# Decode attention over a paged cache, issued in pieces between the steps of three prompt tiles

## The chip, the cores and the metric

One Trainium2 chip, all 8 of its cores. Every core runs the same program on its own share of the batch: one prompt of 2048 positions and 16 decode sequences of 8 new positions. No core talks to another. The metric is the device time of the slowest core in microseconds (us). Five engines run side by side, each with its own instruction queue, in order: PE (TensorE, matmuls), ACT (ScalarE), DVE (VectorE), POOL (GpSimd) and SP, which here only issues transfers. Transfers are issued from SP's queue (q1 in the profile) or POOL's (q0, which here carries the transfers that convert f32 to bf16) and run on the core's 16 DMA engines.

## The reference

One decoder layer is applied to two sets of rows: the prompt (`x_prompt`, causal, no past) and the decode rows (`x_sample`, 8 new positions behind 2048 cached ones).

```python
h = rmsnorm(x, g_pre_mix) * (1 + sc1) + sh1
u_pool, q, k, v = jnp.split(h @ w_in, ...)           # 4 blocks of 512 columns
y_pool, pool_state = pool_mix(u_pool, pool_prefix, pos0, w_pool, pool_scale)
o = causal_attention(q, k_all, v_all, pos0, rel_bias, lam)   # two softmax maps per head, subtracted
o = rmsnorm(o, g_head) * (1.0 - lam_init)
x = x + gt1 * rmsnorm(concat([y_pool, o]) @ w_out, g_post_mix)
h2 = rmsnorm(x, g_pre_ffn) * (1 + sc2) + sh2
up, conv_state = causal_dwconv(h2 @ w_up, conv_prefix, conv_w, conv_b)   # width 3
f = (gelu(gate) * val) @ w_down
x = x + gt2 * rmsnorm(f, g_post_ffn)
```

For the decode rows `k_all` and `v_all` are 16 pages of 128 positions for each sequence, found through `page_table`, and then the 8 new rows. `pool_state` and `conv_state` of the decode rows come in and go out too. The two sets share the weights and nothing else.

## The kernel before

**Order.** `get_program` emits a prologue, then the decode rows as one tile of 128 columns (`run_tile(True, 0)`, called the sample tile), then four prompt tiles of 512 columns (`run_tile(False, t)`). Each `S.add(engine, fn, r, w)` appends to its engine's queue and works out from the named keys in `r` and `w` which semaphores to wait for; the engines' own order is the order of the calls. An ACT or DVE instruction that needs an earlier one of the same engine waits for its semaphore as well; PE does not wait for PE.

**Prologue.** Constants and the bias band `Mb`, then 12 blocks of the conditioning matrix, each converted by POOL's queue into one of two buffers (L248), multiplied (L254) and added to `modT` (L258).

**A tile** (sample or prompt) runs these stages: norm (L298 to L329); input projection in 12 chunks of 8 matmuls (L397) and V (L436 or L450); pooling mixer, with running sums on POOL (L475), one DVE operation (L480) and one matmul per group (L490); attention; norm of each head (L645); output projection in 8 chunks (L662); norms; the up projection in 44 chunks (L689); the down projection in 8 chunks of 22 matmuls (L729); norm; output. A chunk of the up projection is followed by a POOL copy of the two halo columns in (L692), an ACT copy out of PSUM (L693), a POOL copy of the new halo out (L695), an ACT scale (L697) and two DVE operations (L700, L703); every second chunk also by a gelu on ACT (L706). PSUM: `mm` two banks, `st` two, `accO`, `accL`, `ssp` and `misc` one each.

**Weights.** `load_w` gives 25 blocks of 1 MB to three buffers in turn. In the sample tile a block is read as f32 and converted by POOL's queue (L385), then stored as bf16 to `wscr` in DRAM by SP (L386, L388 loads it back); the prompt tiles load it from there.

**Prompt attention.** For each of 4 heads, 2 maps and each block of 128 keys: scores on PE (L527), exp on ACT, two matmuls on PE (L554, L556), with the scores two blocks ahead. K and V of the whole prompt stay in `KVb`, 16 blocks of 128 keys, of which tile t fills four.

**Sample attention** uses the same 16 blocks of `KVb` as a ring: for each of the 16 sequences 16 gathers on POOL's queue (L577, each 128 rows of 4 KB f32, stored as bf16), 8 score matmuls of 8 columns for each page (L584), two exps for each half, 40 matmuls of 16 or 64 columns for each half (L606, L608), and then the new rows (L618 to L640).

## Time and profile before

| | |
|---|---|
| median of 3 runs | 2869.05 us (2865.46 to 2884.89) |
| profiled execution | 2867.35 us, span of its slowest core (7) 2865.8 us |
| other cores' spans | 2796.0 to 2858.4 us |
| busy share of the span | PE 51%, weight loads 20%, DVE 32%, ACT 31%, POOL 18% |
| sample tile and prologue | 0 to 1014 us |
| prompt tiles 0 to 3 begin at | 1014, 1409, 1829 and 2294 us |

### The profile page before, as it was taken

What the parts mean: (1) busy time and instruction counts of PE and PEld (TensorE: products, weight loads), DVE (VectorE), ACT (ScalarE), POOL (GpSimd) and SP (SyncE); (2) the same over time, 40 slices, a digit from 0 to 9 for tenths busy, and PEclk for the clock granted to TensorE, in tenths of its full rate; (3) what the DMA queues carried; (4) which work ended last, traced back from release to release, by engine and by line L of the source; (5) the groups of instructions that cost most, each with busy time, mean ns of one, the idle gap of its engine ahead of it and who ended that gap; (6) DMA issues with size and microseconds to landing.
All of it is one profiled execution on the core that took longest, in us unless ns stands there. A gap on an engine that the chain in (4) does not pass through costs nothing.

```text
span 2865.8 us, 29055 instructions; the slowest of 8 cores (2796.0 to 2865.8 us)
## 1 busy us (share of the span) xinstructions
PE 1455.2 (51%) x8790; PEld 568.7 (20%) x8790; DVE 919.4 (32%) x1368; ACT 876.1 (31%) x1614; POOL 502.9 (18%) x794
## 2 busy tenths in 40 slices
PE   1231222222222344468468478369658657974926
PEld 1211212222221211123121123121123211111302
DVE  1110000000322025476215475313458222234821
ACT  0010000000222022366224365224347223433721
POOL 0032445554011001023010032010004001000410
PEclk9975555555556565679675689665579875556967
DMA  8989999999466931013420024320013331000383
GB/s 141 193 24 98 140 135 142 145 145 147 105 146 149 214 110 59 24 65 132 147 88 0 30 77 144 118 88 1 0 46 132 115 121 45 1 0 30 118 37 110
DMA packets 101260, 269.49 MB, mean 94 GB/s; under 512 B 31055, under 2 KB 34895, under 8 KB 80372
## 3 DMA queue, kind: packets, MB, share of 16 engines
q0 software_dynamic: 42336, 106.06, 25.2%
q1 hardware_dynamic: 58772, 161.59, 19.0%
q8 instruction: 74, 1.21, 0.2%
q14 instruction: 78, 0.64, 0.1%
HBM read 328.30 MB, written 45.35 MB: 130 GB/s over the span
## 4 chain that ended last, share of the span: by engine, by line
PE 32%; DMA 19%; issue 14%; DVE 13%; ACT 11%; POOL 8%; another core or an unknown queue 2%; ACTq 0%; POOLq 0%; DVEq 0%; SPq 0%
PE ps_mm L729 6%; DMA sb_KVb<-kvcache_l,sb_idx 5%; PE ps_st L527 4%; ACT sb_U L693 4%; PE ps_mm L397 3%; DVE sb_rstd L308 3%; DMA sb_wbuf<-w_up_l 3%; POOL sb_halo L695 3%; DMA sb_wbuf<-wscr 3%; PE ps_mm L554 2%; PE ps_mm L662 2%; POOL sb_U L692 2%; PE ps_accO L554 2%; DMA sb_wbuf<-w_ada_l 2%
## 5 line engine op out<-in xcount | busy, mean ns | idle before, releaser
L689 PE MATMUL ps_mm<-sb_hT,sb_wbuf 128*128 128x512 bf16 (+1 forms) x1760 | 375.4, 368 | 202.9 <-DMA sb_wbuf<-w_up_l 108.4
L695 POOL COPY sb_halo<-sb_U 128x2 f32<-128x2 f32 (+1 forms) x220 | 104.8, 476 | 1173.3 <-ACT sb_U L693 1173.3
L577 POOL DMA_INDIRECT sb_KVb<-kvcache_l,sb_idx x256 | 240.5, 939 | 270.5 <-PE ps_st L584 120.5
L729 PE MATMUL ps_mm<-sb_gT,sb_wbuf 128*128 128x512 bf16 (+1 forms) x880 | 193.4, 388 | 132.3 <-DMA sb_wbuf<-w_down_l 61.4
L689 PEld LDWEIGHTS ps_mm<-sb_hT,sb_wbuf 128*128 128x128 bf16 x1760 | 163.0, 107 | 415.4 <-issue 290.8
L300 PE MATMUL ps_ssp<-sb_sqb,sb_ones_b 128*128 128x512 bf16 (+1 forms) x116 | 54.7, 483 | 283.2 <-ACT sb_sqb L298 282.4
L700 DVE SCALAR_TENSOR_TENSOR sb_yv<-sb_U,sb_params,sb_yv 128x512 f32<-128x512 f32 (+1 forms) x220 | 147.2, 669 | 155.6 <-ACT sb_yv L697 155.1
L584 PE MATMUL ps_st<-sb_qT,sb_KVb 64*128 64x8 bf16 x2048 | 65.0, 167 | 236.0 <-issue 145.3
L693 ACT ACTIVATE sb_U<-ps_mm 128x512 f32<-128x512 f32 (+1 forms) x220 | 115.9, 527 | 187.9 <-PE ps_mm L689 125.5
L527 PE MATMUL ps_st<-sb_qT,sb_KVb 64*128 64x512 bf16 (+1 forms) x320 | 172.4, 541 | 0.0
L697 ACT ACTIVATE sb_yv<-sb_U,sb_params 128x512 f32<-128x512 f32 (+1 forms) x220 | 165.4, 752 | 21.1 <-ACT sb_U L693 0.7
L308 DVE RECIPROCAL sb_rstd<-sb_rstd 128x512 f32<-128x512 f32 (+1 forms) x32 | 88.1, 2752 | 223.1 <-ACT sb_rstd L304 223.1
L703 DVE SCALAR_TENSOR_TENSOR sb_yv<-sb_U,sb_params,sb_yv 128x512 f32<-128x512 f32 (+1 forms) x220 | 147.6, 671 | 23.3 <-DVE sb_yv L700 0.5
L534 DVE SCALAR_TENSOR_TENSOR sb_stg<-ps_st,sb_Mb 128x256 f32<-128x256 f32 (+1 forms) x152 | 55.9, 374 | 277.9 <-PE ps_st L527 257.4
L543 ACT ACTIVATE sb_pT<-ps_st 128x512 bf16<-128x512 f32 x168 | 100.0, 598 | 126.5 <-PE ps_st L527 125.7
L729 PEld LDWEIGHTS ps_mm<-sb_gT,sb_wbuf 128*128 128x128 bf16 x880 | 90.7, 112 | 230.9 <-issue 173.2
L397 PE MATMUL ps_mm<-sb_hT,sb_wbuf 128*128 128x512 bf16 (+1 forms) x480 | 100.3, 374 | 61.0 <-ACT sb_hT L320 48.5
L336 DVE RECIPROCAL sb_rstd<-sb_rstd 128x512 f32<-128x512 f32 x8 | 26.8, 3353 | 325.6 <-ACT sb_rstd L334 325.6
L596 DVE SCALAR_TENSOR_TENSOR sb_stg<-ps_st,sb_nb 128x32 f32<-128x32 f32 x32 | 6.1, 191 | 367.2 <-ACT sb_pTs L594 315.1
L475 POOL TENSOR_TENSOR sb_U<-sb_uT 128x526 f32<-128x526 f32 (+1 forms) x20 | 20.1, 1003 | 576.9 <-ACT sb_uT L411 381.3
L344 ACT ACTIVATE sb_mT<-ps_mm,sb_MG 128x512 f32<-128x512 f32 x64 | 44.0, 688 | 225.7 <-PE ps_mm L729 193.0
L298 ACT ACTIVATE sb_sqb<-sb_xT 128x512 bf16<-128x512 f32 (+1 forms) x80 | 43.7, 564 | 223.9 <-DMA sb_xT<-xT_p 100.8
(139 smaller groups left out, 2060.4 us busy)
## 6 DMA issues: line engine op xcount, KB each, us to landing
sb_wbuf<-wscr SPq DMA_DIRECT2D x100, 1024.0 KB, 5.1
wscr<-sb_wbuf SPq DMA_DIRECT2D x25, 1024.0 KB, 4.1
sb_wbuf<-w_ada_l POOLq DMA_DIRECT2D x12, 1024.0 KB
sb_wbuf<-w_up_l POOLq DMA_DIRECT2D x11, 1024.0 KB
sb_wbuf<-w_down_l POOLq DMA_DIRECT2D x8, 1024.0 KB
sb_xT<-xT_p SPq DMA_DIRECT2D x4, 2048.0 KB, 8.5
yT_p<-sb_xT SPq DMA_DIRECT2D x32, 256.0 KB, 2.7
sb_wbuf<-w_in_l POOLq DMA_DIRECT2D x4, 1024.0 KB
```

The source lines that it names most:

```text
L308: S.add("dve", lambda e: e.reciprocal(out=rstd[:, 0:Wt], in_=rstd[:, 0:Wt]), r=["rstd"], w=["rstd"])
L397: last = e.matmul(mm[b][:, 0:Wt], lhsT=wtile[:, kc, col:col + 128], rhs=hT[:, kc, 0:Wt], start=(kc == 0), stop=(kc == KC - 1))
L527: S.add("pe", lambda e: e.matmul(stp[sb_][:, col0:W], lhsT=KVb[c * 64:(c + 1) * 64, kb, h * 128:(h + 1) * 128], rhs=qT[c * 64:(c + 1) * 64 ...
L554: S.add("pe", lambda e: e.matmul(aO[:, col0:W], lhsT=KVb[:, kb, 512 + h * 128:512 + (h + 1) * 128], rhs=pT[pb][:, col0:W], start=(kb == 0) ...
L577: pool_dma(lambda e, n=n, ri=ri: e.indirect_dma_start(out=KVb[:, ri, :], out_offset=None, in_=kv_d, in_offset=bass.IndirectOffsetOnAxis(ap ...
L689: last = e.matmul(mm[b][:, 0:Wt], lhsT=wupv[:, pr, kc, a * 128:(a + 1) * 128], rhs=hT[:, kc, 0:Wt], start=(kc == 0), stop=(kc == KC - 1))
L693: S.add("act", lambda e, a=a, b=b, Uv=Uv: e.activation(out=Uv[:, a, :, 2:SL2], in_=seg(mm[b][:, 0:Wt]), func=AF.Copy), r=["mm%d" % b, "U%d ...
L695: S.add("pool", lambda e, ch=ch, a=a, Uv=Uv: e.tensor_copy(out=halo[:, ch, 0:nseg, :], in_=Uv[:, a, :, L:L + 2]), r=["U%d_%d" % (ub, a)], ...
L697: S.add("act", lambda e, ch=ch, a=a, Uv=Uv, Yv=Yv: e.activation(out=Yv[:, a, :, :], in_=Uv[:, a, :, 2:SL2], func=AF.Identity, scale=P("cw2 ...
L700: S.add("dve", lambda e, ch=ch, a=a, Uv=Uv, Yv=Yv: e.scalar_tensor_tensor(out=Yv[:, a, :, :], in0=Uv[:, a, :, 1:1 + L], scalar=P("cw1", 1, ...
L703: S.add("dve", lambda e, ch=ch, a=a, Uv=Uv, Yv=Yv: e.scalar_tensor_tensor(out=Yv[:, a, :, :], in0=Uv[:, a, :, 0:L], scalar=P("cw0", 1, ch) ...
L729: last = e.matmul(mm[b][:, 0:Wt], lhsT=wdv[:, i * 128:(i + 1) * 128], rhs=gT[:, i, 0:Wt], start=(i == 0), stop=(i == NFC - 1))
```

## The change

Three things are moved.

1. **Weights.** All 25 blocks are converted by POOL's queue from DRAM to DRAM (`conv_w`): four ahead of the 12 conditioning blocks, 21 behind them. `load_w` loads from `wscr` in every tile; the sample tile no longer converts or stores.
2. **The sample tile is cut in two.** Part A (norm, input projection, V, pooling mixer) comes first; its queries go to `qbd`, a block-diagonal layout in which one matmul of 16 columns gives both maps of a head; its V rows go through `vscr` in DRAM. Part B (head norms, output projection, up, down) comes after prompt tile 3.
3. **Sample attention becomes 80 units**: for each of 16 sequences four of four pages (`bg_pages`) and one for the new rows (`bg_final`). `bg_site` stands behind each chunk of the projections and each key block of the prompt attention, adds a credit, and emits a unit for each 7.0 of it. The credits are 1.7 for a chunk of input, V, output and up projection, 0.7 for a key block and 4.8 for a down chunk. By these all 80 units are issued in tiles 0 to 2: 25, 28 and 27. By stages tiles 0, 1 and 2 have 3, 4 and 4 units in the input projection and V, 4, 6 and 10 in the attention, 2 each in the output projection, 10, 11 and 10 in up, and 6, 5 and 1 in down. The pages are gathered into the four-block groups of `KVb` that the prompt does not use yet: three groups in tile 0, two in tile 1, one in tile 2; the gathers for a group are issued right behind the unit that used it last.

Besides, the halo copies of the up projection move from POOL to ACT.

```diff
+BG_US = 7.0
+    def conv_w(bid, src2d):
+        pool_dma(lambda e: e.dma_start(out=wscr[bid], in_=src2d), w=["wscr%d" % bid])
+    for blk in range(4):
+        conv_w(blk, w_in_d[blk].rearrange("p k c -> p (k c)"))
     S.add("act", lambda e: e.activation(out=cTs[:], in_=cT[:], func=AF.Silu), r=["cT"], w=["cTs"])
     for blk in range(12):
...
+    for blk in range(2):
+        conv_w(4 + blk, w_out_d[blk].rearrange("p k c -> p (k c)"))
+    for grp in range(11):
+        conv_w(6 + grp, w_up_d[grp].rearrange("p a k c -> p (a k c)"))
+    for blk in range(8):
+        conv_w(17 + blk, w_down_d[blk].rearrange("p k c -> p (k c)"))
+    def bg_gather(s, q, slot):
+        for p in range(4):
+            n = s * NPG + q * 4 + p
+            blk = slot * 4 + p
+            pool_dma(lambda e, n=n, blk=blk: e.indirect_dma_start(out=KVb[:, blk, :], out_offset=None, in_=kv_d,
+                     in_offset=bass.IndirectOffsetOnAxis(ap=idx[:, n:n + 1], axis=0)), r=["idx"], w=["kvb%d" % blk])
+    def bg_pages(s, q, slot):
+        pbuf = (q % 4) * 4
+        def sc(e):
+            for p in range(4):
+                blk = slot * 4 + p
+                for h in range(4):
+                    o = p * 64 + h * 16
+                    last = e.matmul(misc[:, o:o + 16], lhsT=KVb[:, blk, h * 128:(h + 1) * 128], rhs=qbd[:, h, s, :], start=True, stop=True,
+                                    skip_group_check=True)
+            return last
+        bkeys = ["kvb%d" % (slot * 4 + p) for p in range(4)]
+        S.add("pe", sc, r=bkeys + ["qbd"], w=["misc"])
+        nfar = 3 if q == 3 else 4
+        S.add("act", lambda e: e.activation(out=pTs[:, pbuf:pbuf + nfar, :], in_=misc[:, 0:nfar * 64].rearrange("p (g x) -> p g x", x=64),
+                                            func=AF.Exp, scale=0.125), r=["misc"], w=["pTs"])
+        if q == 3:
...
+        def pv(e):
+            for p in range(4):
+                blk = slot * 4 + p
+                for h in range(4):
+                    e.matmul(misc[:, 256 + h * 16:256 + (h + 1) * 16], lhsT=KVb[:, blk, 512 + h * 128:512 + (h + 1) * 128],
+                             rhs=pTs[:, pbuf + p, h * 16:(h + 1) * 16], start=(p == 0 and h == 0), stop=False, skip_group_check=True)
+                last = e.matmul(misc[:, 320:384], lhsT=ones_b[:, :], rhs=pTs[:, pbuf + p, :], start=False, stop=(p == 3), skip_group_check=True)
+            return last
+        S.add("pe", pv, r=bkeys + ["pTs", "ones_b"], w=["misc"])
+        if q == 0:
...
+            S.add("dve", lambda e: e.tensor_tensor(out=bgt[:, 256:384], in0=misc[:, 256:384], in1=bgt[:, 256:384], op=ALU.add),
+                  r=["misc", "bgacc"], w=["bgacc"])
+    def bg_final(s):
+        sp_dma(lambda e: e.dma_start(out=vnb[:, s % 2, :], in_=vscr[s]), r=["vscr%d" % s], w=["vnb%d" % (s % 2)])
...
+    def bg_begin(tile):
+        slots = {0: [1, 2, 3], 1: [2, 3], 2: [3]}.get(tile, [])
...
+    def bg_site(tile, cost=1.7):
+        if tile != bgsched["tile"] or not bgq:
+            return
+        bgstate["site"] += cost
+        while bgstate["site"] >= BG_US:
+            bgstate["site"] -= BG_US
+            if not bg_emit_one():
+                break
...
-            if samp:
-                pool_dma(lambda e, i=i: e.dma_start(out=wbuf[i][:], in_=dsrc), w=["wbuf%d" % i])
-                sp_dma(lambda e: e.dma_start(out=wscr[bid], in_=wflat), r=["wbuf%d" % i], w=["wscr%d" % bid])
-            else:
-                sp_dma(lambda e: e.dma_start(out=wflat, in_=wscr[bid]), r=["wscr%d" % bid], w=["wbuf%d" % i])
+            sp_dma(lambda e: e.dma_start(out=wflat, in_=wscr[bid]), r=["wscr%d" % bid], w=["wbuf%d" % i])
...
+                    S.add("dve", lambda e, b=b, s=s: e.tensor_copy(out=vnb[:, s % 2, :], in_=mm[b][0:8, :]), r=["mm%d" % b], w=["vnb%d" % (s % 2)])
+                    sp_dma(lambda e, s=s: e.dma_start(out=vscr[s], in_=vnb[:, s % 2, :]), r=["vnb%d" % (s % 2)], w=["vscr%d" % s])
...
+        if samp and part == "A":
+            build_bg_units()
             return
...
                     S.add("pe", f, r=["wbuf%d" % ui] + hkeys, w=["mm%d" % b])
-                    S.add("pool", lambda e, ch=ch, a=a, Uv=Uv: e.tensor_copy(out=Uv[:, a, :, 0:2], in_=halo[:, ch, 0:nseg, :]), r=["halo"], w=["U%d_%d" % (ub, a)])
+                    if not samp:
+                        bg_site(t)
+                    S.add("act", lambda e, ch=ch, a=a, Uv=Uv: e.activation(out=Uv[:, a, :, 0:2], in_=halo[:, ch, 0:nseg, :], func=AF.Copy), r=["halo"], w=["U%d_%d" % (ub, a)])
...
-        if STAGE >= 1:
-            run_tile(True, 0)
+        run_tile(True, 0, "A")
         for t in range(NT):
-            if STAGE >= 2 + t:
-                run_tile(False, t)
+            run_tile(False, t)
+        run_tile(True, 0, "B")
```

## Rows read from the trace of the kernel before

**Rows 1.** Windows: stretch, length, busy of PE PEld DVE ACT POOL, clock, DMA

```profile
0.00:106.00 106.00, 20.11 (x400) 14.06 (x400) 9.21 (x40) 6.51 (x14) 8.62 (x21) 1.00 0.89 149
106.00:194.00 88.00, 40.72 (x234) 18.86 (x234) 21.56 (x54) 16.90 (x39) 8.95 (x14) 0.83 0.67 105
194.00:724.00 530.00, 126.63 (x3537) 103.39 (x3537) 28.30 (x112) 36.65 (x130) 242.02 (x260) 0.50 0.99 132
768.00:931.00 163.00, 39.37 (x352) 34.83 (x350) 38.22 (x111) 39.90 (x111) 27.38 (x100) 0.57 0.60 142
931.00:1014.00 83.00, 21.89 (x184) 18.97 (x184) 7.45 (x26) 5.80 (x18) 2.63 (x5) 0.50 0.80 192
```

**Rows 2.** Windows, core 7: the four prompt tiles

```profile
1014.00:1409.00 395.00, 224.83 (x856) 81.22 (x856) 196.68 (x242) 159.55 (x262) 52.32 (x99) 0.73 0.24 83
1409.00:1829.00 420.00, 271.38 (x952) 88.23 (x952) 198.74 (x242) 180.01 (x302) 53.62 (x99) 0.72 0.22 78
1829.00:2294.00 465.00, 321.61 (x1048) 96.17 (x1048) 199.63 (x242) 199.52 (x334) 54.37 (x99) 0.70 0.20 70
2294.00:2866.00 572.00, 377.98 (x1144) 105.54 (x1144) 199.96 (x242) 218.55 (x366) 52.93 (x98) 0.65 0.25 57
```

**Rows 3.** Windows, tile 1: input projection, attention, output, up, down

```profile
1436.00:1460.00 24.00, 23.35 (x96) 9.74 (x96) 2.07 (x3) 6.91 (x12) 1.06 (x1) 0.90 0.09 32
1496.00:1587.00 91.00, 81.10 (x190) 14.88 (x190) 44.51 (x57) 37.91 (x88) 0.00 (x0) 0.50 0.00 0
1619.00:1636.00 17.00, 16.76 (x71) 7.04 (x69) 0.00 (x0) 9.35 (x15) 0.00 (x0) 0.92 0.16 62
1667.00:1765.00 98.00, 83.42 (x352) 31.76 (x350) 79.46 (x110) 73.74 (x111) 42.48 (x87) 0.97 0.34 119
1765.00:1808.00 43.00, 41.37 (x184) 18.33 (x184) 0.00 (x0) 10.28 (x16) 0.00 (x0) 0.96 0.35 123
```

**Rows 4.** Timeline, DVE: start, length, instruction; conditioning blocks, first and last of 12

```profile
37.29 0.23 DVE L258 TENSOR_TENSOR sb_modT<-ps_mm,sb_params 128x68 f32<-128x68 f32 x1 [0.70 <-PE ps_mm L254]
...
105.88 0.23 DVE L258 TENSOR_TENSOR sb_modT<-ps_mm,sb_params 128x68 f32<-128x68 f32 x1 [6.00 <-PE ps_ssp L300]
```

**Rows 5.** DMA issues, whole run: transfers, KB each, median us to landing

```profile
sb_uT<-spool_l SPq DMA_DIRECT2D x4, 120.0 KB, 2.9
pool_s<-sb_uT SPq DMA_DIRECT2D x4, 120.0 KB, 26.2
```

**Rows 6.** Groups of ACT, whole run: count, busy, mean ns, idle before; a two-column instruction

```profile
L216 ACT ACTIVATE sb_lamw<-sb_lamw 128x2 f32<-128x2 f32 x1 | 0.2, 203 | 0.0
```

**Rows 7.** Timeline of one half and one page of the sample attention

```profile
472.88 0.66 ACT L590 ACTIVATE sb_pTs<-ps_st 128x256 bf16<-128x256 f32 x2 [12.03 <-PE ps_st L584]
473.79 0.26 PE L606 MATMUL ps_accO<-sb_pTs,sb_KVb 128*128 128x16 bf16 x4 [1.16 <-ACT sb_pTs L590]
...
475.02 0.21 PE L608 MATMUL ps_accL<-sb_pTs,sb_ones_b 128*128 128x64 bf16 x1
...
477.91 0.27 PE L584 MATMUL ps_st<-sb_qT,sb_KVb 64*128 64x8 bf16 x8 [1.13 <-DMA sb_KVb<-kvcache_l,sb_idx]
```

**Rows 8.** Timeline, ACT: a table load and the exp behind it

```profile
1494.02 1.28 ACT L543 ACT_TABLE_LOAD   x1
1495.31 1.08 ACT L543 ACTIVATE sb_pT<-ps_st 128x512 bf16<-128x512 f32 x2
```

**Rows 9.** Windows: down in tile 2; gap and down in tile 3

```profile
2230.00:2274.00 44.00, 42.53 (x183) 18.47 (x183) 0.00 (x0) 10.11 (x16) 0.00 (x0) 0.93 0.35 120
2744.00:2791.00 47.00, 0.00 (x0) 0.00 (x0) 0.00 (x0) 0.00 (x0) 0.00 (x0) 0.50 1.13 31
2791.00:2842.00 51.00, 50.09 (x183) 20.25 (x183) 0.00 (x0) 9.89 (x16) 0.00 (x0) 0.78 0.37 137
```

**Rows 10.** Page, costliest groups: the gathers

```profile
L577 POOL DMA_INDIRECT sb_KVb<-kvcache_l,sb_idx x256 | 240.5, 939 | 270.5 <-PE ps_st L584 120.5
```

**Rows 11.** Groups of ACT, up projection of tile 1

```profile
L693 ACT ACTIVATE sb_U<-ps_mm 128x512 f32<-128x512 f32 x44 | 25.9, 589 | 17.9 <-POOL sb_U L692 14.0 <-PE ps_mm L689 3.9
```

More of the change, by code:

```diff
@@ L273, in build_program, with build_bg_units @@
     nmm = [0]
-    def run_tile(samp, t):
+    converted = set()
+    bgq = []
+    bgstate = {"site": 0}
+    def build_bg_units():
+        for s in range(NS):
+            for q in range(4):
+                bgq.append(("pages", s, q))
+            bgq.append(("final", s, 0))
+    bgsched = {"tile": -1, "slots": [], "k": 0, "pending_gather": []}
+    def bg_gather(s, q, slot):
[4 more added lines that the diff above has]
+                     in_offset=bass.IndirectOffsetOnAxis(ap=idx[:, n:n + 1], axis=0)), r=["idx"], w=["kvb%d" % blk])
@@ new lines, in bg_begin @@
+    def bg_begin(tile):
+        slots = {0: [1, 2, 3], 1: [2, 3], 2: [3]}.get(tile, [])
+        bgsched["tile"] = tile
+        bgsched["slots"] = slots
+        bgsched["k"] = 0
+        bgsched["inflight"] = []
+        pages = [u for u in bgq if u[0] == "pages"]
+        for i in range(min(len(slots), len(pages))):
+            u = pages[i]
+            slot = slots[bgsched["k"] % len(slots)]
+            bgsched["k"] += 1
+            bg_gather(u[1], u[2], slot)
+            bgsched["inflight"].append((u, slot))
@@ new lines, in bg_emit_one @@
+    def bg_emit_one():
+        if not bgq or not bgsched["slots"]:
+            return False
+        u = bgq[0]
+        if u[0] == "final":
+            bgq.pop(0)
+            bg_final(u[1])
+            return True
+        if not bgsched["inflight"] or bgsched["inflight"][0][0] != u:
+            return False
+        bgq.pop(0)
+        _, slot = bgsched["inflight"].pop(0)
+        bg_pages(u[1], u[2], slot)
+        gathered = set(x[0] for x in bgsched["inflight"])
+        for v in bgq:
+            if v[0] == "pages" and v not in gathered:
+                bg_gather(v[1], v[2], slot)
+                bgsched["inflight"].append((v, slot))
+                break
+        return True
@@ new lines, in bg_site, with bg_flush @@
+    def bg_site(tile, cost=1.7):
[5 more added lines that the diff above has]
+            if not bg_emit_one():
+                break
+    def bg_flush():
+        while bgq:
+            if not bgsched["slots"]:
+                bgsched["slots"] = [3]
+            if not bg_emit_one():
+                u = next(v for v in bgq if v[0] == "pages")
+                slot = bgsched["slots"][-1]
+                bg_gather(u[1], u[2], slot)
+                bgsched["inflight"] = [(u, slot)]
@@ L275, in run_tile @@
+    def run_tile(samp, t, part="AB"):
         nseg = NS if samp else 1
@@ L285, in mbc @@
             return tile3[:, kc, c0:c0 + nseg].unsqueeze(2).to_broadcast([128, nseg, L])
-        if samp:
+        if not samp:
+            bg_begin(t)
+        if samp and part == "B":
+            bg_flush()
             sp_dma(lambda e: e.dma_start(out=halo[:].rearrange("p a s l -> p (a s l)"), in_=sconv_d.rearrange("p a s l -> p (a s l)")), r=["halo"], w=["halo"])
-        elif t == 0:
+            S.add("dve", lambda e: e.tensor_copy(out=mixin[:, 0:4, 0:WS], in_=mixs[:]), r=["mixs"], w=["mixin%d" % g for g in range(4)])
+        elif (not samp) and t == 0:
             S.add("dve", lambda e: e.memset(uT[:, :, 0:16], 0.0), r=["uT"], w=["uT"])
@@ new lines, in run_tile @@
+            if samp:
+                for g in range(4):
+                    sp_dma(lambda e, g=g: e.dma_start(out=pool_so[:, g, :, :], in_=uT[:, g, 0:NS * 24].rearrange("p (s l) -> p s l", l=24)[:, :, 9:24]), r=["uT"], out=True)
+            else:
+                if t == NT - 1:
+                    sp_dma(lambda e: e.dma_start(out=pool_po, in_=uT[:, :, 16 + W - 15:16 + W]), r=["uT"], out=True)
+                else:
+                    S.add("pool", lambda e: e.tensor_copy(out=uT[:, :, 0:16], in_=uT[:, :, W:W + 16]), r=["uT"], w=["uT"])
```

339 lines of the change are left out of this document (157 added, 182 removed).

## The prediction

> **What bounds the kernel now.** I read the windows first, stage by stage, since the page's busy shares mix stages with different limits. The reader is to see in [rows 1] that the sample attention holds 530 us in which no compute engine is half busy (PE 127 us, POOL 242) and the DMA engines are at 0.99: it waits for gathers, 2.07 us each (530 / 256). The sample tile's up and down stages, 163 and 83 us, have PE, ACT and DVE busy for 40 us at most: they wait for weight conversions. In the prompt tiles [rows 2] DMA is at 0.20 to 0.25 and PE at 57 to 69% of the time. Inside a tile [rows 3] the projections run PE nearly without a break at a clock of 0.90 to 0.97, the attention at 0.50 and still 81 of 91 us, while DMA is at 0.00 to 0.35. So the DMA time that the sample attention needs is there to be had in the tiles, PE time hardly is.
>
> **What is removed, and when tile 0 begins.** It begins at 1014 now. In the change four conversions precede the conditioning blocks. Those are 11 steps from 37.29 to 105.88, 6.24 us each [rows 4], so the conditioning ends 25 us later, at 131. The sample tile's front (88 us, [rows 1]) would end at 219. But 21 conversions now run beside it, 131 us at that price, until 262. The front's pool state comes in four transfers of 120 KB made of short pieces. The same size took 2.9 us with POOL's queue quiet and 26.2 us beside the gathers [rows 5], so on shared DMA engines these short pieces are let through in turns, and I expect them only when the conversions are done. Then 12 us for the four, and 26 us, a bit over a quarter of the front, for its last stage of four and tile 0's own input: 300. **Minus 714 us.** Bounds: 219, if nothing is held up; 431, if a conversion from DRAM to DRAM, which no row shows, costs twice the nearest row.
>
> **Part B at the end.** The 290 us from 724 to 1014 shrink. In up the loads no longer convert; ACT becomes the limit with 39.9 us [rows 1] and 88 halo copies of 0.20 each (the row of that size, [rows 6]): 58, with hand-offs 65 instead of 163. Down: between its 22 us of PE and 83; a prompt tile gets its eight blocks within 43 us without waiting [rows 3], so 50 with the closing norm. That leaves 159. Its first steps run under tile 3's last norm, which needs DVE only: **plus 145**, bounds 120 and 200.
>
> **The 80 units** are issued in line: PE comes to a unit's score matmuls, then to its value matmuls, which wait for the exp, and everything behind them on PE waits too. So I count a unit at its length on PE, not at zero.
> - *Input, V, output, down (29 units).* 8 score matmuls take 0.27 us, so 16 take 0.5; exp 0.4 and two hand-offs of 0.25; 40 value matmuls take 1.44 us (473.79 to 475.23), so 20 take 0.7 [rows 7]. Together 2.1 us, 61 in all. Exp, sqrt and gelu need tables, and a switch is 1.28 us [rows 8]; here about four a tile: 16.
> - *Attention (20 units).* PE is nearly full there, so 2.1 again: 42.
> - *Up (31 units).* An exp between two gelus costs two switches and 0.4 us of exp: 2.95 us of ACT. ACT is busy 74 of 98 us [rows 3], and the 88 halo copies add 18, so the 2.95 has no cover: that is the floor. The ceiling is the PE chain, 2.1 + 1.28 us, behind up to 2 us of ACT work that is queued before the exp: 5.3. I take the middle, 4.1: 127.
> - *The clock.* Each unit puts a wait and small matmuls into stages that run at 0.9 and more. One step into a stage at the lower level shows in tile 3's down: 51 us at 0.78 against 44 at 0.93 in tile 2, 7 us, after a wait of 47 us [rows 9]. A unit's wait is about 1 us, so I take a quarter of 7 for each of the 29 units: 50. Bounds 0 and 200.
> - *POOL's queue.* The gathers wait there for the unit's value matmuls, and the pooling mixer's running sums queue behind them: four gathers of 0.94 [rows 10], about 4 us a tile, 12. In tile 2 there is one group, so a unit's pages are requested only after the last unit: 3.8 us of issue and 2 to 8 us of transfer against about 8 us to the next site in the projections. I take 10; bounds 0 and 75.
>
> SP's queue gets 16 small loads of V rows, which wait for nothing that is late. Sum of the units: 61 + 16 + 42 + 127 + 50 + 22 = **plus 318**.
>
> **At nothing** I count the halo copies in the prompt tiles: POOL's answer cost ACT 14.0 us of waiting in up [rows 11], against 18 us of copies on ACT; if ACT has no idle time left they cost up to 13 us a tile. The 47 us gap in tile 3 [rows 9] stays: no engine works in it while DMA is fully busy, and what precedes it is the store of the conv state in 8-byte pieces, on SP's queue ahead of the down weights, which is unchanged.
>
> **Sum:** 2865.8 - 714 + 145 + 318 = 2615 us of span. The profiled execution's own time is 1.6 us above its span and the median 3.2 above it: I predict **2618 us**.
>
> One rule of the Trainium skill speaks against the change. In [rows 8] the exp starts 0.01 us after a load of 1.28 us ends, so I priced a switch at 1.28. The Trainium skill, ScalarE: Activation LUTs, What ACT_TABLE_LOAD costs, puts a drain of about 1.38 us beside the load, 2.66 us for a switch; by that the 74 switches would add 102 us, 2720. The trace shows no drain there.
>
> **Rivals.**
> 1. *The units hide.* ACT catches up with PE, a unit in up costs the floor of 2.95 (minus 36), no clock is lost (minus 50), half of the attention's units fall into DVE waits (tile 0 has PE busy 225 of 395 us, [rows 2]; minus 21), no group is late (minus 10), and tile 0 begins at 275: 2476. For it: DVE is free enough. Against it: the in-order wait on PE. Chance 0.22.
> 2. *Conversions between two DRAM buffers cost twice.* Tile 0 begins 131 us later: 2749. It speaks for it that they read and write the same memory, against it that the conditioning blocks already ran at a steady pace. Chance 0.10.
> 3. *A switch costs twice the row* in the change, because it falls between dependent instructions: 74 times 1.28, 2713. It speaks against it that the exp in [rows 8] starts at once. Chance 0.05.
> 4. *PE loses its clock in tiles 0 to 2: slower than before.* The attention shows that PE can be busy 81 of 91 us and stay at 0.50 [rows 3]. If the units' waits keep the projections there, input goes from 24 to 42 us (23.35 x 0.90 / 0.5), output from 17 to 31, up from 98 to 162, down from 43 to 79: 132 us a tile, 96 in tile 2, whose down stage has one unit; 360, less the 50 counted: 2928. It decides when the clock in up falls under about 0.6. Against it: up holds 0.97 with PE busy 83 of 98 us. Chance 0.06. The Trainium skill, TensorE: Matmul & The Clock Gate, HAM oscillation, describes this: bursts of matmuls parted by waits fall back to the low clock each time. The 0.97 in up, through its short waits, does not bear that out.
>
> **How the numbers follow.** My forecast has 0.50, the rivals 0.43, and 0.07 is for sizes beyond these. From 2440 to 2780 the range holds nearly all of the forecast's own spread (start of tile 0 -40 to +30, units in up -36 to +45, clock -50 to +50), rivals 2 and 3 and most of rival 1: about 0.8. A measurement of this kernel can tell about 1% from no change, 28 us. Faster by more than that: all but rival 4 and part of the 0.07, 0.91; within it 0.03; slower 0.06.
>
> **What would show it.** Right: tile 0's input load near 300 us; the conversions' transfers in POOL's queue before it; in up of tiles 0 to 2 about 140 us against 98, with two table loads for each unit; a projection clock of 0.8 or more; tile 3 as before with its gap; about 155 us behind it. Wrong: tile 0 later than 350, or a clock near 0.5 in up (too low a price), or up under 120 us (too high). It would be wrong altogether if PE's longest waits in tiles 0 to 2 were for gathers.

## The result and the profile after

The changed kernel takes **2826.44 us** (2814.36 to 2866.19, 38 runs) against 2864.07 (2833.07 to 2900.31, 38 runs) of the kernel before: a ratio of 0.9933, with an interval of 0.9912 to 0.9953. It is faster by 0.7%, some 19 us, where 8.6% was forecast. Both kernels have executions in which the cores of one die run at a lower clock and take longer: the ratio leaves these out (so it gives 19 us where the medians differ by 38), and as cores 0 to 3 were such in the profiled one, the rows here are of core 7, span 2807.9, as those of before were (2865.8).

Windows of the changed kernel, core 7: the conversions, then tiles 0 to 2 from norm to norm, then tile 3 with what follows it (columns as in [rows 1]).

```profile
143.00:354.00 211.00, 13.60 (x136) 11.30 (x136) 9.65 (x34) 7.57 (x24) 0.00 (x0) 0.67 0.99 121
488.00:990.00 502.00, 265.34 (x1621) 111.02 (x1621) 212.15 (x292) 208.59 (x404) 99.15 (x99) 0.71 0.50 112
990.00:1521.00 531.00, 314.35 (x1825) 121.37 (x1825) 215.36 (x295) 233.13 (x449) 106.76 (x107) 0.70 0.47 110
1521.00:2100.00 579.00, 369.18 (x1858) 128.72 (x1858) 217.58 (x299) 250.00 (x479) 88.78 (x91) 0.68 0.40 93
2100.00:2808.00 708.00, 438.44 (x1764) 158.95 (x1764) 266.76 (x437) 297.12 (x709) 10.78 (x10) 0.65 0.30 77
```

Tile 0's norm began at 1022 before and begins at 488 now: minus 534. The three tiles take 502 + 531 + 579 = 1612, where from norm to norm they took 395, 422 and 464, 1281: plus 331. Tile 3 and what follows took 563 (2303 to 2866) and takes 708: plus 145. 2866 - 534 + 331 + 145 = 2808. So the account closes, and beside the forecast (minus 714, plus 318, plus 145) one term stands out: tile 0 starts 180 us later than forecast. The 58 us of this core are more than the kernel's 19, because core 7 was the last core before and is the first one after: tile 0's input was issued at 951 (core 2) to 1014 us (core 7) before, while its norm now begins at 488 to 497 on every core.

The stages of tile 1, then up, gap and down of tile 3, same columns; they answer to [rows 3] and [rows 9].

```profile
1008.00:1037.00 29.00, 25.67 (x184) 12.33 (x184) 1.97 (x4) 7.92 (x14) 7.50 (x8) 0.92 0.40 65
1084.00:1189.00 105.00, 87.27 (x353) 20.26 (x353) 49.24 (x73) 39.62 (x95) 15.05 (x16) 0.50 0.26 41
1219.00:1245.00 26.00, 21.41 (x143) 9.65 (x143) 0.58 (x2) 11.66 (x19) 4.70 (x5) 0.84 0.36 82
1277.00:1422.00 145.00, 105.32 (x674) 47.54 (x674) 81.76 (x124) 111.56 (x224) 34.46 (x32) 0.85 0.55 128
1429.00:1485.00 56.00, 46.79 (x316) 22.32 (x316) 3.01 (x10) 12.37 (x22) 13.21 (x15) 0.94 0.72 169
2442.00:2538.00 96.00, 82.63 (x352) 31.95 (x352) 76.52 (x104) 82.19 (x193) 0.00 (x0) 0.98 0.25 88
2538.00:2593.00 55.00, 0.01 (x1) 0.04 (x2) 4.35 (x6) 2.88 (x6) 0.00 (x0) 0.53 1.05 26
2593.00:2635.00 42.00, 41.23 (x183) 18.14 (x183) 0.00 (x0) 9.78 (x16) 0.00 (x0) 0.96 0.50 167
```

The clock stays at 0.84 or more in these stages outside attention (the lowest of input, output, up and down in tiles 0 to 2 is 0.82, input of tile 2), so rival 4 did not happen. Up with units takes 145 us; up of tile 3, which has the halo copies on ACT but no unit, takes 96. The gap of tile 3 stands.

What the front waited for, 143 to 488 (us in total, times, longest); its transfers in the list of DMA issues, with POOL's queue (packets, MB, share); and from SP's timeline (start, length of the issue) the store of the pool state and the load of tile 0's input:

```profile
PE ps_mm L599 <- DMA sb_wbuf<-wscr: 114.7, 1, 114.7
PE ps_mm L553 <- DMA sb_wbuf<-wscr: 84.1, 3, 28.5
```

```profile
q0 software_dynamic: 42816, 111.30, 28.6%
...
pool_s<-sb_uT SPq DMA_DIRECT2D x4, 120.0 KB, 65.6
kT_s<-sb_stg SPq DMA_DIRECT2D x4, 64.0 KB, 36.1
```

```profile
403.90 14.26 SPq L663 DMA_DIRECT2D pool_s<-sb_uT  x4
418.25 40.62 SPq L452 DMA_DIRECT2D sb_xT<-xT_p  x1
```

The 21 conversions keep the DMA engines at 0.99 from 143 to 354: 211 / 21 = 10.05 us each, not 6.24. The front's own transfers come through late one after another: three weight blocks up to 28.5 us each, the stores of kT_s 36 us, the fourth weight block 114.7. Once the conversions are done the sample's V stage still has to run (358 to 389), and then the pool state is loaded and, from 404 on, stored again. The store needs 65.6 us, and tile 0's input, issued at 418 behind it on the same queue, is not there until 488. ([rows 5] has 26.2 for the same store before; that is the median of its four transfers, and the last of them landed 71.6 us after its issue.)

Last, one unit in up of tile 1, from the timeline (start, length, instruction, idle before), and ScalarE's table loads in that stage, from its groups (count, busy, mean ns, idle before).

```profile
1342.73 0.81 PE L791 MATMUL ps_mm<-sb_hT,sb_wbuf 128*128 128x512 bf16 x3
...
1343.38 0.55 PE L319 MATMUL ps_misc<-sb_qbd,sb_KVb 128*128 128x16 bf16 x16
...
1344.96 1.28 ACT L325 ACT_TABLE_LOAD   x1
...
1346.26 0.38 ACT L325 ACTIVATE sb_pTs<-ps_misc 128x256 bf16<-128x256 f32 x1
...
1346.79 0.24 PE L337 MATMUL ps_misc<-sb_pTs,sb_KVb 128*128 128x16 bf16 x4 [2.86 <-ACT sb_U L796]
...
1347.37 2.75 PE L791 MATMUL ps_mm<-sb_hT,sb_wbuf 128*128 128x512 bf16 x6
```

```profile
L810 ACT ACT_TABLE_LOAD x11 | 14.1, 1283 | 0.2
...
L325 ACT ACT_TABLE_LOAD x8 | 10.3, 1283 | 0.1
```

PE ends the scores at 1343.93, then stands for 2.86 us, while ACT finishes its backlog, loads a table and makes the exp. In the whole stage PE stands so for 23.8 us before 8 of the 11 units and for 9.4 before two more. The releaser named is the ACT instruction after the exp; the exp is what was waited for. Up's matmuls behind the unit take 0.46 us each (2.75 / 6) where those ahead of it took 0.27 (0.81 / 3): the granted clock is 0.99 from 1343 to 1347, 0.50 from 1347.37 to 1350.12, and 0.96 in the 3 us behind that.

### The profile page after: what moved, and what is told of

Same layout as the page of the kernel before. It is cut to its first block, busy times and chain, and to the rows that moved or that the text cites. A ratio compares the mean times of both kernels' runs of the same rounds, so it can differ in the third digit from the quotient of the medians.

```text
span 2860.7 us, 26311 instructions; the slowest of 8 cores (2807.9 to 2860.7 us)
## 1 busy us (share of the span) xinstructions
PE 1480.2 (52%) x7596; PEld 569.4 (20%) x7702; DVE 943.3 (33%) x1418; ACT 1013.1 (35%) x2095; POOL 341.1 (12%) x374
## 4 chain that ended last, share of the span: by engine, by line
PE 35%; ACT 16%; DMA 14%; DVE 13%; issue 9%; another core or an unknown queue 9%; POOL 2%; ACTq 0%; DVEq 0%; SPq 0%; POOLq 0%
PE ps_mm L833 7%; PE ps_mm L791 6%; DMA sb_wbuf<-wscr 5%; PE ps_st L695 4%; PE ps_mm L553 4%; ACT sb_U L797 3%; DVE sb_rstd L468 3%; PE ps_mm L762 2%; PE ps_mm L722 2%; PE ps_accO L722 2%; DMA sb_wbuf<-w_ada_l 2%; ACT sb_yv L801 2%; PE ps_mm L724 2%; PE ps_accL L724 2%
## 5 line engine op out<-in xcount | busy, mean ns | idle before, releaser
L791 PE MATMUL ps_mm<-sb_hT,sb_wbuf 128*128 128x512 bf16 (+1 forms) x1723 | 428.8, 415 | 106.5 <-ACT sb_U L796 48.3
L308 POOL DMA_INDIRECT sb_KVb<-kvcache_l,sb_idx x276 | 269.9, 978 | 1311.6 <-PE ps_misc L339 1120.0
L791 PEld LDWEIGHTS ps_mm<-sb_hT,sb_wbuf 128*128 128x128 bf16 x1760 | 183.6, 116 | 340.6 <-issue 274.9
L833 PE MATMUL ps_mm<-sb_gT,sb_wbuf 128*128 128x512 bf16 (+1 forms) x863 | 201.8, 400 | 87.4 <-DMA sb_wbuf<-wscr 71.6
L553 PE MATMUL ps_mm<-sb_hT,sb_wbuf 128*128 128x512 bf16 (+1 forms) x470 | 114.1, 415 | 133.7 <-DMA sb_wbuf<-wscr 84.7
L705 ACT ACTIVATE sb_pT<-sb_stg 128x256 bf16<-128x256 f32 (+1 forms) x152 | 57.2, 376 | 169.1 <-DVE sb_stg L702 135.3
L337 PE MATMUL ps_misc<-sb_pTs,sb_KVb 128*128 128x16 bf16 x1024 | 44.2, 175 | 124.9 <-ACT sb_U L796 62.9
L724 PE MATMUL ps_mm<-sb_pT,sb_ones_b 128*128 128x512 bf16 (+3 forms) x160 | 91.0, 569 | 7.0 <-ACT sb_pT L708 4.6
L724 PE MATMUL ps_accL<-sb_pT,sb_ones_b 128*128 128x512 bf16 (+3 forms) x160 | 91.1, 569 | 5.8 <-issue 3.0
L762 PE MATMUL ps_mm<-sb_mixin,sb_wbuf 128*128 128x512 bf16 (+1 forms) x314 | 74.6, 398 | 33.5 <-ACT sb_mixin L747 25.2
```

Of the source, the lines that this page charges most:

```text
L308: pool_dma(lambda e, n=n, blk=blk: e.indirect_dma_start(out=KVb[:, blk, :], out_offset=None, in_=kv_d, in_offset=bass.IndirectOffsetOnAxis ...
L553: last = e.matmul(mm[b][:, 0:Wt], lhsT=wtile[:, kc, col:col + 128], rhs=hT[:, kc, 0:Wt], start=(kc == 0), stop=(kc == KC - 1))
L724: S.add("pe", lambda e: e.matmul(aL[:, col0:W], lhsT=ones_b[:, :], rhs=pT[pb][:, col0:W], start=(kb == 0), stop=(kb == nkb - 1)), r=["ones ...
L762: last = e.matmul(mm[b][:, 0:Wt], lhsT=wbuf[wi][:, kc, j * 128:(j + 1) * 128], rhs=mixin[:, kc, 0:Wt], start=(kc == 0), stop=(kc == KC - 1))
L791: last = e.matmul(mm[b][:, 0:Wt], lhsT=wupv[:, pr, kc, a * 128:(a + 1) * 128], rhs=hT[:, kc, 0:Wt], start=(kc == 0), stop=(kc == KC - 1))
L833: last = e.matmul(mm[b][:, 0:Wt], lhsT=wdv[:, i * 128:(i + 1) * 128], rhs=gT[:, i, 0:Wt], start=(i == 0), stop=(i == NFC - 1))
```

## The experiments

Tile 0's start is read each time from its first square of the input. "After" is the changed kernel; spans and stages are those of the core named, ratios are to the kernel before. Each experiment starts from the changed kernel unless it says otherwise.

**e1: scratch rows that can't be joined.**

```
-    wscr = nc.dram_tensor("wscr", [25, 128, KC * 512], BF16, kind="Internal").ap()
+    wscr = nc.dram_tensor("wscr", [25, 128, KC * 512 + 64], BF16, kind="Internal").ap()
```

> All 25 conversions and all units as in the changed kernel; only the scratch rows are 64 columns apart, so that a row of 8 KB can't be joined with its neighbour. Theory A (the front lost its time because the conversions go out as packets of 32 KB, 4.7 us each, and every SP transfer takes turns with them): the conversions go back to 8 KB packets, SP's loads and stores of the front land in about 10 us instead of 28 to 36, tile 0's norm begins at 300 to 350 instead of 476, and the time is about 130 to 170 us less, 2655 to 2700. Rival (the 21 conversions need that much of the DMA engines in whatever pieces): tile 0 begins at 450 to 490 and the time stays at 2810 to 2840. Rival (a copy from DRAM to DRAM costs more per byte): conversions still 10 us each, their end stays near 354, but the front's own transfers may be shorter; tile 0 near 420, time near 2770.

2773.15 us, ratio 0.9701 (0.9582 to 0.982). POOL's queue, two windows, and tile 0's first square, core 7:

```profile
q0 software_dynamic: 45216, 111.30, 28.7%
```

```profile
143.00:180.00 37.00, 10.52 (x96) 9.30 (x96) 7.91 (x27) 4.75 (x16) 0.00 (x0) 0.86 0.99 159
180.00:353.00 173.00, 47.11 (x128) 13.10 (x128) 11.45 (x18) 9.95 (x18) 0.00 (x0) 0.61 0.98 115
```

```profile
434.36 1.15 ACT L458 ACTIVATE sb_sqb<-sb_xT 128x512 bf16<-128x512 f32 x2 [64.27 <-DMA sb_xT<-xT_p]
```

The queue has 2400 packets more for the same bytes, 96 a block: 128 packets of 8 KB in place of 32 of 32 KB. The sample's input projection ends at 180 instead of 243 and its V stage runs within the conversions. But the conversions still fill the DMA engines (0.98 to 0.99) until 353. So it came as the second rival had it (a conversion still 10 us, tile 0 near 420, 2770): the large packets did hold up the front's transfers, for 54 us of the 180; the 10 us for a conversion do not come from them. Of the 54, some 45 are the V stage, which no longer runs behind the conversions.

**e2: conversions through SBUF, at first use.**

```
 def load_w(dsrc, bid):
...
+    if bid not in converted:
+        converted.add(bid)
+        pool_dma(lambda e, i=i: e.dma_start(out=wbuf[i][:], in_=dsrc), w=["wbuf%d" % i])
+        sp_dma(lambda e: e.dma_start(out=wscr[bid], in_=wflat), r=["wbuf%d" % i], w=["wscr%d" % bid])
+    else:
         sp_dma(lambda e: e.dma_start(out=wflat, in_=wscr[bid]), r=["wscr%d" % bid], w=["wbuf%d" % i])
```

> Conversions through SBUF as in the kernel before, at each block's first use: w_in in part A, w_out, w_up and w_down in tile 0 (POOL loads and converts, SP stores the block). Nothing goes from DRAM to DRAM; the units stay. Theory A: the front is free of foreign transfers, tile 0 begins at 215 to 250 instead of 476; tile 0 is 10 to 40 us longer, because a block that is converted arrives every 8.6 us at best (the sample's up and down before: 19 blocks in 163 us). Time 2590 to 2640. Rival (the conversions only move: their DMA work has to be done somewhere, and tile 0 waits for it instead of the front): tile 0 is longer by 150 us or more and the time is within 2760 to 2830.

2764.40 us, ratio 0.9657 (0.9513 to 0.98). Tile 0's norm begins at 270, but the tile takes 664 us instead of 502: the rival's numbers. Waits in its up, 541 to 755:

```profile
POOL sb_KVb L298 <- PE ps_misc L329: 193.9, 8, 55.1
...
PE ps_mm L786 <- DMA sb_wbuf<-w_up_l: 68.0, 7, 11.0
```

The work moved, yet not because the DMA engines were full: their share in this stage is 0.54. A unit's gathers wait on POOL for the unit's value matmuls, 194 of 214 us, and the weight loads, now on the same queue, wait behind them. In down it is the same: PE waits 80.4 us for blocks of w_down there.

**e3: no units.** The gathers, scores, exps and sums of the cached attention are left out and its output is a constant; conversions and part B stay.

```
         if samp and part == "A":
-            build_bg_units()
             return
```

> No unit of the cached attention is emitted (its gathers, scores, exp, sums and the finals are left out, the attention's output is a constant); front, conversions and part B stay. Theory: the units cost the three tiles 106, 111 and 114 us, so tiles 0 to 2 take 395, 420 and 465 as before and the time is about 330 less, 2480 to 2510. Rival (the tiles are longer for another reason: halo copies on ACT, the weights' loads, a lower clock of the whole chip): tiles 0 to 2 stay above 430, 455 and 500, and the time is above 2580. In both, tile 0 still begins at 460 to 490.

2458.24 us, ratio 0.8587 (0.8463 to 0.8711). Tiles 0 to 2 from norm to norm, core 7:

```profile
456.00:855.00 399.00, 225.31 (x856) 81.45 (x856) 197.55 (x242) 170.53 (x351) 11.02 (x11) 0.73 0.24 83
855.00:1279.00 424.00, 270.44 (x952) 88.51 (x952) 199.91 (x242) 191.85 (x391) 11.02 (x11) 0.72 0.22 77
1279.00:1743.00 464.00, 316.89 (x1048) 95.48 (x1048) 201.25 (x242) 211.00 (x422) 11.02 (x11) 0.70 0.20 71
```

Within 4 us the tiles are those of before, with the halo copies on ACT: the units cost the tiles 103, 107 and 115 us, and nothing else does. Tile 0 begins at 456 and not at 488 here; e5 comes back to this. Set against this run, stage by stage over the three tiles (us over the stage without units, units by the schedule, price of one):

```
            after: us  units  one     e7 (below): us  units  one
input           24       8    3.0               57      12    4.8
V                5       3    1.7               10       5    2.0
attention       39      20    2.0               58      28    2.1
output          16       6    2.7               38       9    4.2
up             164      31    5.3                0       0     -
down            33      12    2.8              102      26    3.9
```

**e4: no table loads in up.** The gelu becomes an exp of the same size (another function is computed).

```
-  func=AF.Gelu_apprx_tanh)
+  func=AF.Exp, scale=0.01)
```

> The gelu of up is replaced by an exp of the same size, so that no table is loaded in up of tiles 0 to 2 (the function computed is another; tile 3's up, which has no units, is the control, 96 us before). Theory S (the two table loads of 1.28 us are what makes a unit in up cost 5.5 us): up of tiles 0 to 2 falls from 150, 145 and 157 to about 125 each, and the time by 60 to 90 us. Rival P (TensorE waits in line for the exp, which stands behind ACT's backlog, and the table is a small part of that): up falls by 10 us or less in each tile, the time by less than 30 us.

2756.07 us in the profiled run (three runs, up to 2786.73), 70 less than the median of after and without an interval; theory S had 60 to 90. Up of tiles 0, 1 and 2, core 7, and one wait in tile 2's:

```profile
728.00:847.00 119.00, 96.58 (x658) 45.21 (x658) 82.00 (x125) 85.21 (x208) 37.06 (x32) 0.90 0.68 154
1233.00:1348.00 115.00, 93.97 (x658) 44.84 (x656) 80.79 (x124) 84.23 (x203) 37.77 (x32) 0.92 0.65 158
1783.00:1926.00 143.00, 103.48 (x658) 46.69 (x658) 82.03 (x125) 85.65 (x206) 31.07 (x28) 0.82 0.52 126
```

```profile
PE ps_misc L319 <- DMA sb_KVb<-kvcache_l,sb_idx: 23.5, 6, 7.1
```

In tiles 0 and 1 up falls by about 30 us, some 3 us for each of its 10 or 11 units, so the table loads are a good half of a unit's 5.3. In tile 2 it falls by 12, from 155: faster units come to wait for their gathers (23.5 us, 6.7 in after), since that tile has a single group of cache blocks.

**e5: pool state in one piece.** The sample's pool state goes through a compact tile, both ways.

```
+        pin = mT[:, 4:6, :].rearrange("p a b -> p (a b)")[:, 0:960]
+        pout = mT[:, 6:8, :].rearrange("p a b -> p (a b)")[:, 0:960]
+        if samp and part == "A":
+            sp_dma(lambda e: e.dma_start(out=pin, in_=spool_d.rearrange("p g s l -> p (g s l)")), w=["mT4", "mT5"])
...
+                sp_dma(lambda e: e.dma_start(out=pool_so.rearrange("p g s l -> p (g s l)"), in_=pout), r=["mT6", "mT7"], out=True)
```

VectorE copies between uT and these two tiles in place of the eight transfers.

> The changed kernel with the sample's pool state moved through a compact tile: one load of 3840 bytes a partition at the start of part A and copies on VectorE, and the same on the way out, in place of 8192 pieces of 60 bytes each way. Conversions and units stay. Theory F (behind the conversions' end at 354 the front spends 122 us, 84 more than forecast, of which the pieces of 60 bytes are the most: they hold SP's queue and tile 0's input load stands behind them): V still ends at about 389, the mixer at 395 to 400, tile 0's norm begins at 410 to 425 instead of 488, and the time is 55 to 75 us less. Rival (it is the 12 gathers beside it that hold the input load back): tile 0 begins at 455 to 480, and the time is less by under 30 us.

2774.62 us, ratio 0.9732 (0.9411 to 1.0053). The store and tile 0's first square, core 4, and then the same two in e3, core 7:

```profile
pool_s<-sb_mT SPq DMA_DIRECT2D x1, 480.0 KB, 4.2
```

```profile
403.32 0.36 SPq L670 DMA_DIRECT2D pool_s<-sb_mT  x1
...
426.06 1.15 ACT L462 ACTIVATE sb_sqb<-sb_xT 128x512 bf16<-128x512 f32 x2 [23.40 <-DMA sb_xT<-xT_p]
```

```profile
399.82 15.69 SPq L664 DMA_DIRECT2D pool_s<-sb_uT  x4
...
456.36 1.15 ACT L459 ACTIVATE sb_sqb<-sb_xT 128x512 bf16<-128x512 f32 x2 [45.48 <-DMA sb_xT<-xT_p]
```

Tile 0 starts 62 us earlier than on core 7 in after (68 earlier than on core 4 there): 4.2 us for the store instead of 65.6. From the store's issue to the norm it takes 23 us instead of 84 (77 on core 4). The 12 gathers stand beside the store in both, so alone they do not hold the input load. But they add to what the pieces do: in e3, with the pieces and without gathers, it is 57 us. So of the 61 us between 84 and 23, some 27 come only with both. The interval of the ratio takes in 1 (two runs); the verdict rests on the trace.

**e6: conversions behind part A.** e1 and e5 together, and the 21 conversions issued at part A's end; tile 0's units start at its output projection.

```
         if samp and part == "A":
             build_bg_units()
+            for blk in range(2):
+                conv_w(4 + blk, w_out_d[blk].rearrange("p k c -> p (k c)"))
+            for grp in range(11):
+                conv_w(6 + grp, w_up_d[grp].rearrange("p a k c -> p (a k c)"))
+            for blk in range(8):
+                conv_w(17 + blk, w_down_d[blk].rearrange("p k c -> p (k c)"))
             return
```

> As the run before, with the scratch rows padded to 8 KB packets, and the 21 conversions of w_out, w_up and w_down issued behind part A's mixer instead of ahead of part A; units of tile 0 start at its out-projection, since their gathers lie behind the conversions in POOL's queue. The same bytes from DRAM to DRAM, but beside tile 0's in-projection and attention (some 200 us that ask little of the DMA engines). Theory (the front waited for the conversions, nothing else): part A ends near 165, tile 0's norm begins at 175 to 200 instead of 488, the conversions end near 380 and tile 0's out-projection waits for little; tile 0 is longer than 502 us by at most 40; time 2540 to 2620. Rival (tile 0 waits for them instead, its own loads and stores being held up as part A's were): tile 0 is longer by 100 us or more, time 2650 to 2750.

2743.80 us, ratio 0.9624 (0.9355 to 0.9892). The issue of tile 0's input, and its first square, core 4:

```profile
224.65 1.75 SPq L450 DMA_DIRECT2D sb_xT<-xT_p  x1
```

```profile
319.79 1.15 ACT L456 ACTIVATE sb_sqb<-sb_xT 128x512 bf16<-128x512 f32 x2 [96.02 <-DMA sb_xT<-xT_p]
```

Part A ends at 224, not 165 (I had left out its V stage, 31 us, and a wait of 10 us for its weights), and the norm begins at 320, not 200. Neither side named the reason: the input load, 2 MB in pieces of 2 KB, now takes turns with the conversions and needs 95 us. Tile 0 is 541 long, 39 more than in after, as the theory had it, but with 18 units and not 25; the other 7 went to tiles 1 and 2, which take 543 and 624, 12 and 45 more than in after. The time fell into the rival's range (2650 to 2750).

**e7: no units in up.** The 31 go to the other stages.

```
-                    if not samp:
-                        bg_site(t)           # in up
...
-        while bgstate["site"] >= BG_US:
+        per = {0: 3.6, 1: 4.4, 2: 5.8}[tile]
+        while bgstate["site"] >= per:
```

> The changed kernel with no unit inside up: the 31 units of up go to the other stages of tiles 0 to 2 (a unit per 3.6, 4.4 and 5.8 us of their estimated work). Theory (a unit costs 5.5 us in up and about 2.1 in attention and the dense stages): up returns to 95 to 100 in tiles 0 to 2, 160 us less, and the other stages take 31 units at 2.1 to 3, 65 to 95 more; the time falls by 60 to 100 us. Rival (closer together, the units wait for their gathers: four of 0.94 us on POOL and some 6 us to landing, with two slots or one): up returns to 96, but attention of tiles 1 and 2 grows by 50 us or more each, and the time is the same or above.

2832.09 us, ratio 0.9973 (0.9928 to 1.0018). Up and down of tile 0, attention of tile 1, core 0:

```profile
771.00:866.00 95.00, 82.30 (x352) 32.06 (x352) 75.88 (x103) 81.58 (x191) 0.00 (x0) 0.98 0.31 111
872.00:946.00 74.00, 57.89 (x469) 28.42 (x469) 5.56 (x20) 13.59 (x27) 26.07 (x28) 0.85 0.78 162
...
1101.00:1212.00 111.00, 91.81 (x497) 24.79 (x497) 50.29 (x78) 40.73 (x100) 28.06 (x30) 0.50 0.47 86
```

Nothing is gained, as the rival said, but not where it said: attention takes its units at 2.1 each as before; input, output and down take theirs at 4.8, 4.2 and 3.9 instead of 3.0, 2.7 and 2.8 (table above). In these runs a dense stage's price rises when its units come close together. PE's waits for gathers are a part of it: 6 us in down of tile 1 and 27 in the dense stages of tile 2.

**e8: value matmuls put off.** A unit's value matmuls, sum and next gather wait for the next site, in up for the second next.

```
+        def late():
             S.add("pe", pv, r=bkeys + ["pTs", "ones_b"], w=["misc"])
...
+            then()
+        bgsched["late"] = late
...
+    def bg_site(tile, cost=1.7, lag=1):
+        bgsched["age"] = bgsched.get("age", 0) + 1
+        if bgsched["age"] >= lag:
+            bg_late()
```

`then` issues the gather of the next unit; lag is 2 in up.

> The changed kernel with each unit's weighted sum, accumulation and next gather put off to the next site (in up to the second next), so that TensorE has other matmuls to run while ScalarE loads its table and makes the exp. Table loads and everything else stay. Theory P (TensorE stands in line for the exp, 1.5 to 2.9 us a unit, and loses its clock by it): up of tiles 0 to 2 falls from 150, 145 and 157 to 115 to 125, attention by 10 us or so in each tile, and the time by 90 to 140 us. Rival S (ScalarE, with two table loads a unit on top of its own 82 us, is the bound of up): up falls by 12 us or less in each tile, the time by less than 50.

2785.88 us, ratio 0.9771 (0.9499 to 1.0044). PE's longest wait in up of tile 1, then of tile 2, core 4:

```profile
PE ps_mm L809 <- ACT sb_U L815: 22.8, 17, 2.7
```

```profile
PE ps_misc L324 <- DMA sb_KVb<-kvcache_l,sb_idx: 44.5, 6, 9.0
```

Up of tiles 0 to 2 goes from 149, 145 and 155 to 133, 134 and 172; the tiles take 476, 502 and 590 instead of 502, 531 and 579. That is nearer to rival S (12 us or less in each tile, time less by under 50: it is 40) than to the theory: the wait in line is gone in tiles 0 and 1, and PE waits for ACT's evacuations instead, ACT being busy 111 of 133 us there. In tile 2 the gather, issued later, is late.

**e9: tile 0's input loaded early.** e6, with the sample's own input in a corner of gT, so that xT is free.

```
+        if samp and part == "A":
+            sp_dma(lambda e: e.dma_start(out=xT[:, :, 0:W], in_=xT_p[:, 0:W].rearrange("(k p) w -> p k w", p=128)), w=["xT%d" % k for k in range(KC)])
```

> As e6, and tile 0's input is loaded at the start of part A (the sample's own input sits in a free corner of gT), so that it is not behind the conversions: in e6 part A ended at 224, and the input load, issued at 225, landed at 318 in pieces of 2 KB that took turns with conversion packets of 8 KB. Theory (that load is all that tile 0 waited for): the norm begins at 225 to 235 instead of 320; the in-projection now runs wholly beside the conversions, so tile 0 is longer by 20 to 50; time 2650 to 2700, 45 to 95 less than e6. Rival (tile 0 needs the converted w_out and w_up, whose conversions end 210 us after 225 wherever its norm stands): tile 0 ends where it ended in e6, its span is longer by the same 90, and the time is within 15 us of e6.

2662.35 us, ratio 0.938 (0.9301 to 0.9459). Tile 0 from norm to norm, and its longest wait on PE, core 7:

```profile
222.00:789.00 567.00, 259.57 (x1423) 105.34 (x1423) 208.32 (x278) 209.64 (x398) 103.19 (x111) 0.68 0.77 136
```

```profile
PE ps_mm L620 <- DMA sb_wbuf<-wscr: 57.5, 1, 57.5
```

As the theory had it: the norm begins at 222 and the tile is 26 us longer than in e6; 81 us are gained. Beside the conversions, with DMA at 0.77, one weight block still costs PE 57.5.

**e10: all of it together.** e9 and e8, units placed by a rate for each tile and stage, and conv_p's store behind the loads of w_down. The three edits were not run apart.

```
+RATE = [{"in": 0, "attn": 0, "out": 0, "up": 11 / 44, "down": 6 / 8},
+        {"in": 5 / 16, "attn": 17 / 64, "out": 2 / 8, "up": 6 / 44, "down": 7 / 8},
+        {"in": 4 / 16, "attn": 12 / 96, "out": 1 / 8, "up": 6 / 44, "down": 3 / 8}]
```

> As e9, with each unit's weighted sum put off as in e8, with the units placed by rate and not by estimated work (of 80: 17 in tile 0, all in up and down; 37 in tile 1, 17 of them in attention; 26 in tile 2, 12 of them in attention; 23 in up over the three tiles instead of 31), and with tile 3's store of conv_p put behind the loads of w_down. Theory (a unit put off costs about 1.4 in attention and in-projection, 2.2 in down, 3.9 in up, where the runs before showed 2.2, 3, 3.3 and 5.3 without it; the gap in tile 3 is the store's 55 us): the units cost 180 to 230 instead of 331, the gap is gone, and the time is 140 to 200 less than e9: 2470 to 2540. Rival (closer together, the units wait for gathers, above all in attention of tiles 1 and 2): attention of tile 1 takes over 115 and of tile 2 over 165, and the time is less by the gap alone or little more, 2580 to 2640.

**2580.04 us** (2572.58 to 2593.91), ratio 0.9091 (0.8965 to 0.9217): faster than both kernels. Tiles 1 and 2 and tile 3 up to part B, core 7:

```profile
780.00:1312.00 532.00, 316.28 (x2095) 125.54 (x2095) 220.70 (x315) 221.17 (x449) 129.87 (x135) 0.70 0.56 124
1312.00:1861.00 549.00, 351.42 (x1822) 120.88 (x1822) 216.25 (x297) 236.43 (x466) 84.70 (x87) 0.69 0.40 96
1861.00:2375.00 514.00, 370.42 (x1144) 104.15 (x1144) 187.03 (x225) 229.14 (x454) 10.78 (x10) 0.69 0.25 55
```

82 us less than e9, where 140 to 200 was expected, and so at the edge of the rival's range. A unit costs 2.9 in tile 1 ((532 - 424) / 37) and 3.3 in tile 2 ((549 - 464) / 26), against 3.8 and 4.3 in after; attention of tile 1 takes 117 with 17 units, which passes the rival's bound of 115, that of tile 2 158, which doesn't. What the rival named is seen: PE waits 40.7 us for gathers in tile 2. Tile 3 is 24 us shorter than in after (538), not 55: the gap is gone, but on this core down takes 69 us beside the store.

## Why the prediction was wrong

**When tile 0 begins: the step that failed.** The 21 conversions were to take 6.24 each and end at 262, with 38 us behind them until tile 0 begins (its norm 8 later, as before: 1014 and 1022). They took 10.05 and ended at 354 (92 late: 211 instead of 131 us, and a start at 143 instead of 131). From there to the norm it took 134 us and not 46, 88 more. Most of these 88 are the store of the pool state in pieces of 60 bytes: from its issue to the norm it is 84 us, in one piece 23 (e5). My sum has no term for this store. I read its 26.2 in [rows 5] for what it says of the state's loads, and put its own place on the queue, ahead of tile 0's input, at nothing. The rest is the V stage (31 us), which I had counted as done beside the conversions and whose weights came only when they ended; the packets of 32 KB kept it there (e1), so the 54 us of e1 are no further part. e6 and e9 show the sum: with the conversions behind part A and the input ahead of them, the norm begins at 222, about the 219 of "nothing held up". So the mechanism that I had (the front shares the DMA engines with the conversions) was right. A price in it was wrong, that of the conversion itself, and what waits in turn behind it was in part left out.

The conversion's price was rival 2, given 0.10; it came at 1.6 times the nearest row (10.05 / 6.24), not twice, and explains 80 of the 180 us. "The conditioning blocks ran at a steady pace" was no evidence against it: those read DRAM and write SBUF. A block is read as 2.10 MB and written as 1.05; counting what goes to and from DRAM, the conversions moved 313 GB/s (3.15 MB / 10.05 us) and the conditioning blocks 336 (2.10 / 6.24), nearly the same rate. The Trainium skill, DMA: Bandwidth & Descriptors, Specifications, gives a core about 358 GB/s of memory bandwidth; by that a block that is read and written would take 8.8 us at least, an estimate, and the trace lies above it. Whether the memory or the copy from DRAM to DRAM sets the 10 us is left open: no run here separates them.

**The 80 units: right in sum (331 for 318), wrong in parts that cancel, which is luck.** Attention came as forecast (2.0 for 2.1). Up was mis-sized: 5.3, the ceiling, for 4.1. I had averaged floor and ceiling, but PE stands in line at nearly every unit (2.86 us in the one shown, 33 us at 10 of the 11 in tile 1), and nothing made room for the lower end. e4 and e8 split the price: some 3 us is tied to the table loads, and taking PE out of the line saves 16 and 11 us a tile in tiles 0 and 1. Input, V, output and down came at 78 for 29 units, 2.7 each, where I had 127 with tables and clock (61 + 16 + 50); some 45 us (325 of e3 less 281 of the table) lie between the stages and were not followed.

**The clock** fell briefly behind units, as the one shown lets one see, but up of tiles 0 to 2 stayed at 0.83 to 0.85: rival 4's condition, under 0.6, was never near. **Rival 3** fell: in e4's up of tiles 0 and 1, 30 us went with some 20 loads of 1.28. A loss of 2.66 for each, as in the Trainium skill, ScalarE: Activation LUTs, What ACT_TABLE_LOAD costs, would have been 53; the measured 1.5 is near the load alone. **Rival 1** fell with e3: it shows what hidden units would look like, and the units make the tiles 103 to 115 us longer than that.

**Halo copies at nothing, the gap in tile 3, part B at 145**: right; up of tile 3 takes 96 us with them ([rows 3]: 98 in tile 1), the gap 55 us ([rows 9]: 47), and tile 3 with what follows 145 more.

**The range** took a 131 us later start for its upper side. Two parts of the same step missed together, by 92 and 88 us; I had bounded only the first, the price of the conversions.
